# A two-layer mixer and feed-forward network on eight cores: first loads and constants in another order, and feed-forward groups in pieces between attention steps

## The chip, the cores and the metric

The kernel runs on the eight cores of one Trainium2 chip. The batch has eight sequences, and each core computes one of them from the first layer to the last; no core waits for another. The metric is the device time in microseconds of the slowest core. Each core has a matrix engine (TensorE, PE in the profile), a vector engine (VectorE, DVE), a scalar engine for activation functions (ScalarE, ACT), a general engine (GpSimd, POOL) and a queue engine (SyncE, SP). TensorE multiplies a stationary tile (`lhsT`, loaded as weights) with a moving tile (`rhs`) into a PSUM bank; PSUM has eight banks of 128 x 512 floats. The engines run by themselves and meet at semaphores.

## What is computed

Each of two layers has a mixing half and a feed-forward half, both with a root-mean-square norm before and after and a residual:

```python
h = rms_norm(x, pre_mix_norm[l])
z = h @ w_in[l]                                   # 1024 -> 1932, split into thirteen parts
mix = concat([y_conv, y_pool, y_sgu, y_nsa])      # four mixers, 256 columns each
x = x + rms_norm(mix @ w_out[l], post_mix_norm[l])
h = rms_norm(x, pre_ffn_norm[l])
f = square(relu(h @ ffn_w1[l]))                   # 1024 -> 4096
x = x + rms_norm(f @ ffn_w2[l], post_ffn_norm[l]) # 4096 -> 1024
```

A sequence has 2048 tokens of 1024 features. The four mixers are a gated causal convolution over 31 tokens with a layer norm and a SiLU; pooling over the last 2, 4, 8 and 16 tokens; a gate over chunks of 128 tokens; and an attention of four heads of 64 columns with three branches: over compressed blocks of keys, over the eight blocks of 64 keys that each token selects, and over a window of 512 keys. Queries and keys are rotated by their positions (`rope`, first 16 columns, eight frequencies), which the sine and cosine tables of the kernel hold. Everything is causal.

## The kernel before

A *unit* is one layer's work on 512 tokens: two layers of four groups make units 0 to 7 (`u`, with group `g = u % 4`). A unit's mixing half needs the keys and the last columns of the units before it in its layer; its feed-forward half needs its mixing half alone. So the feed-forward of unit `v = u - 1` runs beside the mixing of unit `u`: in `pe_program` and in the programs of the other engines there are two generators, `mixer()` and `feed()`, and `merged()` (line 62) writes their instructions into one order for each engine. A generator yields a time; the part with the smaller time comes next. This order is fixed when the program is built; at run time each engine goes through its own in order, and a wait holds everything behind it on that engine.

The times come from two plans. `mixer_plan(g)` (line 173) is a list of the mixing half's parts with a cost each, in about microseconds, and rows `None` for room in which the other generator's work may stand. `FFN` (line 190) is the feed-forward's list: 4.0 of room, 32 groups `w1` of 1.73, 64 groups `w2` of 0.865. `mt` and `ft` (lines 193 and 204) scale each plan to one unit of time, the mixing half beginning 0.12 ahead. So the two halves go forward side by side, in the proportion of their planned sums. Unit 0 has no feed-forward beside it before time 0.88, and after unit 7's mixing the last feed-forward stands alone.

The feed-forward's first product (line 943) makes each 128 x 512 tile of hidden features from eight matmuls, group `w1` number n into PSUM bank 4 + n % 4; ScalarE takes the relu out of the bank (line 1153) and VectorE squares it (line 1602). The second product (line 958) has groups `w2` of four matmuls. A group yields once, at its beginning, so the eight or four matmuls stand together.

The mixing half's parts in order, with TensorE's lines: transposes of the normalized tokens (`hT`, 691); projections by tokens `A` and `B` (707) and by features `feat` (727), with transposes of q and k (`qk`, 743) between; compression (`hid`, 767); compressed scores and values (`cq`, 788, and `cp`, 795); convolution (`conv`, 806); statistics, pooling, gate; then the attention steps `s` (lines 847 to 893); then the output projection (`out`, 917) and the transposes for the feed-forward (`hT2`, 925).

Step n of the attention steps issues the scores of one head against one tile of 128 keys (line 860 in the window branch, which comes first, 862 in the selected branch) and, LAG = 3 steps later, the product with the values (882). Scores alternate between two PSUM banks, so score n waits for the exponential n - 2 on ScalarE (line 1111). Heads go in pairs, and a pair's sum over all its key tiles stays in two banks; when the last values of a pair are added, VectorE scales them out (`head_out`, 1525 to 1538, the bank is free after 1535), and the first values of the next pair wait for that. `LAST[g][branch, pair]` is the last step of a pair. Group 0 has 32 steps, groups 1 to 3 have 64, 80 and 96. The engines have other work between the steps: ScalarE the squares for the next unit's norm (line 983, steps 2, 4, 6 and 8), POOL the Newton iterations for the convolution's layer norm (584 to 590), VectorE its scaling (`conv_scale`, 1508, at step 20), ScalarE then its tanh (1104, before the exponential of step 21) and VectorE its product (`conv_silu`, 1517, at step 23).

The start: SP's queue loads four tiles of x (`load_x`, 455) and then the broadcast parameters `bc` and `gpost`. ScalarE's queue loads positions, frequencies `invf`, columns `cols` and `invp`. POOL's queue loads an identity, waits for x tile 2 (line 596), and loads the projections' weights, constants, and later `w_out` (`load_wm`, 532, ordered by `wm_time`, 560). VectorE's `start()` (1182) clears buffers, waits for all of ScalarE's loads, and computes the rotation angles; then the first norm (1272). ScalarE waits for the clearing before its first square. After the gated features of the convolution are in `gT`, SP and POOL copy them into `RG` at 32 offsets (lines 486 and 630), and the convolution reads `RG`; it also waits for the first half of the compressed branch's output on VectorE (1454).

## Time and profile before

| | |
|---|---|
| time, median of 3 runs | 1800.48 us (1797.27 to 1924.66) |
| the profiled execution's own time | 1800.95 us |
| its span on the slowest core | 1799.8 us (cores: 1786.8 to 1799.8) |
| TensorE busy | 1588.7 us, 88% |
| VectorE, ScalarE, GpSimd busy | 821.7, 827.4, 459.6 us |
| first product, line 943 (2048 matmuls) | 489.6 us |
| second product, line 958 (2048 matmuls) | 492.3 us |
| software queue of POOL | 193.16 MB, 65.4% of the DMA engines' time |
| hardware queue of SP | 90.95 MB, 15.0% |

The span is the time from the first to the last instruction of one core in one profiled execution. Busy time is the union of an engine's instructions; matmuls overlap in their pipeline, so a mean duration of one (390 ns) is longer than the distance to the next.

### The profile page before, as it was taken

The numbers are of one execution on the slowest core, as the hardware profiler recorded it, in microseconds if no ns is written. First come the engines' busy times: TensorE is split into PE (matmuls) and PEld (weight loads), VectorE is DVE, ScalarE is ACT, GpSimd is POOL, SyncE is SP. The second block draws the span as 40 slices with busy tenths as digits, with TensorE's granted clock in tenths as the row PEclk, the third lists the DMA queues.
The fourth block names the chain that finished last, engine by engine and source line by source line (L and its number), as shares of the span: only waits on it lengthen the run. The fifth ranks groups of instructions, "written<-read, shape, count | busy, mean of one in ns | idle before, by whom it ended". The sixth has DMA issues, their size and how long they took to land.

```text
span 1799.8 us, 31960 instructions; the slowest of 8 cores (1786.8 to 1799.8 us)
## 1 busy us (share of the span) xinstructions
PE 1588.7 (88%) x10576; PEld 787.0 (44%) x10576; DVE 821.7 (46%) x1632; ACT 827.4 (46%) x1685; POOL 459.6 (26%) x825
## 2 busy tenths in 40 slices
PE   4657988999899997998989989898989989899898
PEld 2334435444454434544444534444444443454343
DVE  5545362456514574144554456345651456404422
ACT  3344345453654436544344444544365443564322
POOL 3330432132401414013241144112340141300110
PEclk9768999999999999999999999999999998999999
DMA  9924977799667897679958997879966889546995
GB/s 178 205 67 95 205 131 176 144 186 199 125 146 157 176 189 150 127 156 201 199 101 195 171 222 130 179 144 194 194 114 161 155 173 213 109 79 126 202 170 115
DMA packets 89711, 286.20 MB, mean 159 GB/s; under 512 B 14000, under 2 KB 18864, under 8 KB 89552
## 3 DMA queue, kind: packets, MB, share of 16 engines
q0 software_dynamic: 58928, 193.16, 65.4%
q1 hardware_dynamic: 30048, 90.95, 15.0%
q8 instruction: 89, 1.46, 0.3%
q14 instruction: 70, 0.57, 0.1%
q10 hardware_dynamic: 576, 0.06, 0.0%
HBM read 430.42 MB, written 33.55 MB: 258 GB/s over the span
## 4 chain that ended last, share of the span: by engine, by line
PE 71%; DVE 8%; issue 6%; DMA 6%; ACT 6%; POOL 2%; DVEq 0%; ACTq 0%; POOLq 0%
PE ps L943 21%; PE ps L958 21%; PE ps L917 6%; PE ps L707 5%; PE ps L862 3%; PE ps L882 3%; PE ps L727 2%; DMA wm<-w_feat 2%; PE ps L806 2%; PE ps L860 2%; ACT PT L1111 2%; DMA RG<-gT 1%; DMA wm<-cmp_w 1%; PE ps L691 1%; DVE RG L1535 1%
## 5 line engine op out<-in xcount | busy, mean ns | idle before, releaser
L943 PE MATMUL ps<-hT,ws 128*128 128x512 bf16 x2048 | 489.6, 390 | 5.9 <-DVE xf L1614 5.9
L958 PE MATMUL ps<-ws,fT 128*128 128x512 bf16 x2048 | 492.3, 379 | 1.3 <-DMA ws<-ffn_w 1.3
L667 POOL DMA_DIRECT2D ws<-ffn_w x256 | 139.1, 544 | 966.2 <-PE ps L958 562.9
L1111 ACT ACTIVATE PT<-ps 128x512 bf16<-128x512 f32 (+3 forms) x544 | 250.7, 495 | 186.5 <-PE ps L882 152.3
L1602 DVE TENSOR_TENSOR fT<-yb 128x512 bf16<-128x512 f32 x256 | 193.3, 764 | 268.3 <-ACT yb L1153 267.3
L943 PEld LDWEIGHTS ps<-hT,ws 128*128 128x128 bf16 x2048 | 194.7, 100 | 245.9 <-issue 40.3
L958 PEld LDWEIGHTS ps<-ws,fT 128*128 128x128 bf16 x2048 | 187.0, 98 | 192.8 <-issue 1.7
L1153 ACT ACTIVATE yb<-ps 128x512 f32<-128x512 f32 x256 | 152.7, 597 | 254.7 <-PE ps L943 241.4
L882 PE MATMUL ps<-vaug,PT 128*128 128x65 bf16 x1648 | 138.0, 195 | 27.2 <-DVE RG L1535 26.7
L882 PEld LDWEIGHTS ps<-vaug,PT 128*128 128x128 bf16 x1648 | 103.9, 99 | 83.4 <-issue 37.8
L727 PE MATMUL ps<-hT,wm 128*128 128x512 bf16 x504 | 120.8, 388 | 9.8 <-DMA wm<-w_feat 9.1
L862 PE MATMUL ps<-qx,kslc 96*128 96x512 bf16 (+3 forms) x320 | 109.2, 355 | 12.3 <-ACT PT L1111 12.2
L707 PE MATMUL ps<-wm,hT 128*128 128x396 bf16 (+1 forms) x512 | 96.3, 335 | 7.5 <-ACT hT L1006 6.6
L1529 DVE RECIPROCAL hden<-ps 128x8 f32<-128x8 f32 x32 | 6.6, 207 | 210.7 <-PE ps L882 210.7
L860 PE MATMUL ps<-qx,kwin 96*128 96x512 bf16 (+3 forms) x224 | 66.0, 307 | 38.2 <-ACT PT L1111 37.9
L727 PEld LDWEIGHTS ps<-hT,wm 128*128 128x128 bf16 x504 | 48.6, 99 | 73.6 <-issue 20.1
L707 PEld LDWEIGHTS ps<-wm,hT 128*128 128x128 bf16 x512 | 50.2, 99 | 50.5 <-issue 13.0
L630 POOL DMA_DIRECT2D RG<-gT x128 | 63.1, 509 | 25.7 <-DVE gT L1350 24.4
L1121 ACT ACTIVATE hT<-ps 128x1024 bf16<-128x1024 f32 x32 | 32.8, 1024 | 75.5 <-PE ps L917 75.4
L1236 DVE RECIPROCAL rsm<-stm 128x1 f32<-128x1 f32 x68 | 10.8, 159 | 123.3 <-ACT stm L971 123.3
L864 PE MATMUL ps<-tri,identb 128*128 128x128 bf16 x256 | 58.3, 229 | 0.0
L1163 ACT ACTIVATE junk<-ps 128x512 bf16<-128x512 f32 x64 | 38.6, 603 | 37.1 <-PE ps L958 37.1
(232 smaller groups left out, 1934.1 us busy)
## 6 DMA issues: line engine op xcount, KB each, us to landing
ws<-ffn_w POOLq DMA_DIRECT2D x256, 512.0 KB, 10.2
xm<-x SPq DMA_DIRECT2D x32, 512.0 KB, 11.7
wm<-w_out POOLq DMA_DIRECT2D x32, 512.0 KB, 20.2
x_d<-xm SPq DMA_DIRECT2D x32, 512.0 KB, 7.1
xf<-x_d SPq DMA_DIRECT2D x32, 512.0 KB, 20.8
xm<-x_d SPq DMA_DIRECT2D x32, 512.0 KB, 16.1
wm<-w_feat POOLq DMA_DIRECT2D x28, 512.0 KB, 11.4
x_d<-xf SPq DMA_DIRECT2D x16, 512.0 KB, 9.6
```

The lines of the kernel that those rows point to most:

```text
L667: dma(out=ws[:, n % NWS, :], in_=src).then_inc(*ws_in[n % NWS].inc(v, k))
L707: t = T.matmul(ps[:, i, 0:wid], lhsT=hT[:, c, i * 128:(i + 1) * 128], rhs=w, start=(c == 0), stop=(c == 7))
L727: t = T.matmul(ps[:, n % 4, :], lhsT=w, rhs=hT[:, c, :], start=(c == 0), stop=(c == 7))
L860: t = T.matmul(ps[:, n % 2, 0:ncol], lhsT=kwin[0:96, kt * 128:(kt + 1) * 128], rhs=qx[0:96, h, c0:c0 + ncol], start=True, stop=not (diag o ...
L862: t = T.matmul(ps[:, n % 2, 0:ncol], lhsT=kslc[0:96, kt * 128:(kt + 1) * 128], rhs=qx[0:96, h, c0:c0 + ncol], start=True, stop=not (diag o ...
L882: t = T.matmul(ps[:, 2 + h % 2, c0:c0 + 65], lhsT=PT[:, N % NPT, (qt - qlo) * 128:(qt - qlo + 1) * 128], rhs=vaug[:, kt, br, :], start=(fi ...
L917: t = T.matmul(ps[:, bank, :], lhsT=src[:, cc, i * 128:(i + 1) * 128], rhs=w, start=(c == 0), stop=(c == 7))
L943: t = T.matmul(ps[:, 4 + n % 4, :], lhsT=w, rhs=hT2[:, c, :], start=(c == 0), stop=(c == 7))
L958: t = T.matmul(ps[:, 4 + ti, :], lhsT=fT[:, s8 * 4 + c, ti * 128:(ti + 1) * 128], rhs=ws[:, slot, c * 512:(c + 1) * 512], start=(s8 == 0 a ...
L1111: A.activation(out=PT[:, N % NPT, 0:ncol], in_=ps[:, n % 2, 0:ncol], func=AF.Exp, scale=SCALE).then_inc(*act_p.inc(N))
L1153: A.activation(out=yb[:, n % 4, :], in_=ps[:, 4 + n % 4, :], func=AF.Relu).then_inc(*act_relu.inc(v, n))
L1602: V.tensor_tensor(fT[:, n, :], yb[:, n % 4, :], yb[:, n % 4, :], op=ALU.mult).then_inc(*dve_f.inc(v, n))
```

## The change

There are two parts.

At the start, the frequencies are written by eight memsets instead of loaded; the positions are loaded by SP ahead of x; the rotation angles wait for the positions alone. VectorE no longer clears all of `kslc` and `gT`, and clears parts of `kwin` and `qx` behind the first norm instead of before it; the wait for ScalarE's other two loads moves behind that too. ScalarE does one small root before its first square, which brings that function's table. `bc` is loaded behind the copies of `gT` and `gpost` at the first attention step. POOL starts the weights at x tile 1 instead of 2, and in unit 0 `w_out` is loaded at the time of `hid`, behind the copies of `gT`, instead of as soon as its buffers are free.

In all units, TensorE's feed-forward groups yield after every two matmuls, at shares of the group's planned time (`fp`), so that mixing parts can stand between them. The other engines' order of the feed-forward is as before. And `mixer_plan` has a row of room of 1.5 after step `LAST + LAG` of each head pair but the last, that is after the step in which the pair's last values are issued.

```diff
@@ -23,6 +23,7 @@
 SCALE = 0.125
 TWO_PI = 2.0 * math.pi
+INV_FREQ = [float(f) for f in (500000.0 ** (-np.arange(8, dtype=np.float32) * 2.0 / 16.0)).astype(np.float32)]
...
@@ -179,7 +178,11 @@
     rows += [(("conv", 0), 7.0), (("conv", 1), 7.0), (("sel", 0), 0.4), (None, 1.5), (("stat", 0), 0.5), (("stat", 1), 0.5)]
     rows += [(("pool", 0), 0.3), (("pool", 1), 0.3), (None, 1.5), (("sgu", 0), 1.7), (("sgu", 1), 1.7)]
-    rows += [(("s", n), 0.6) for n in range(ns + LAG)]
+    turns = {LAST[g][b] + LAG for b in LAST[g] if b != (0, 1)}
+    for n in range(ns + LAG):
+        rows.append((("s", n), 0.6))
+        if n in turns:
+            rows.append((None, 1.5))
     rows += [(None, 4.0), (("ot", 0), 0.6), (None, 1.0)]
     rows += [(("out", n), 1.75) for n in range(8)]
...
@@ -205,6 +208,11 @@
     b, e = (v + 1 if v else 0.88), v + 2
     return b + (e - b) * FFN.end[name, k] + 1e-4 * after if after else b + (e - b) * FFN.begin[name, k]
+
+
+def fp(v, name, k, share):
+
+    return ft(v, name, k) + share * (ft(v, name, k, 1) - ft(v, name, k))
...
@@ -470,11 +479,9 @@
             def mixer():
                 yield -1.0
+                dma(out=posi[:], in_=pos_d).then_inc(*pos_in.inc())
                 for i in range(4):
                     load_x(0, i, "n1")
-                dma(out=bc[:].rearrange("p a c -> p (a c)"), in_=P["sgu_ln"][0].partition_broadcast(128)).then_inc(*bc_in.inc(0))
-                for w in range(2):
-                    dma(out=gpost[:, w, :], in_=P["post"][0, w].partition_broadcast(128)).then_inc(*post_in[w].inc(0))
                 for u in range(NU):
                     g = u % NG
...
@@ -484,10 +491,16 @@
                             for b in range(2):
                                 dma(out=G[32 * s:32 * s + 32, 4 * ch + b, :], in_=gT[32 * b:32 * b + 32, ch, s:s + 540]).then_inc(*gcopy[ch].inc(u))
+                    if u == 0:
+                        dma(out=bc[:].rearrange("p a c -> p (a c)"), in_=P["sgu_ln"][0].partition_broadcast(128)).then_inc(*bc_in.inc(0))
                     if u < NU - 1:
                         yield mt(u, "cq", 0)
                         for i in range(4):
                             load_x(u + 1, i, "n1")
+                    if u == 0:
+                        yield mt(u, "s", 0)
+                        for w in range(2):
+                            dma(out=gpost[:, w, :], in_=P["post"][0, w].partition_broadcast(128)).then_inc(*post_in[w].inc(0))
                     if u == NG - 1:
                         yield mt(u, "sel", 0, 6)
...
@@ -561,6 +574,8 @@
                 if user(u, k) is None:
                     return -1.0
+                if u == 0:
+                    return mt(0, "hid", 0, 1)
                 uu, kk = user(u, k)
                 return mt(uu, *PIECES[kk], 1)
...
@@ -593,7 +608,7 @@
                 dma(out=identb[:], in_=C["c_ident"]).then_inc(*ident_in.inc())
 
-                q.wait_ge(*xm_in[2].at("n1", 0))
+                q.wait_ge(*xm_in[1].at("n1", 0))
                 for k in range(NWM):
                     load_wm(0, k)
...
@@ -939,6 +954,8 @@
                         q.wait_ge(*ws_in[slot].at(v, n // 2))
                         for c in range(8):
+                            if c in (2, 4, 6):
+                                yield fp(v, "w1", n, c / 8)
                             w = ws[:, slot, c * 256 + (n % 2) * 128:c * 256 + (n % 2 + 1) * 128]
                             t = T.matmul(ps[:, 4 + n % 4, :], lhsT=w, rhs=hT2[:, c, :], start=(c == 0), stop=(c == 7))
...
@@ -955,6 +972,8 @@
                                 q.wait_ge(*act_relu.at(v, 28 + ti))
                         for c in range(4):
+                            if c == 2:
+                                yield fp(v, "w2", place, 0.5)
                             t = T.matmul(ps[:, 4 + ti, :], lhsT=fT[:, s8 * 4 + c, ti * 128:(ti + 1) * 128], rhs=ws[:, slot, c * 512:(c + 1) * 512],
                                          start=(s8 == 0 and c == 0), stop=(s8 == 7 and c == 3))
...
@@ -984,11 +1003,10 @@
             def mixer():
                 yield -0.9
-                A.dma_start(out=posi[:], in_=pos_d).then_inc(*const_in.inc())
-                A.dma_start(out=invf[:], in_=C["c_invf"].partition_broadcast(128)).then_inc(*const_in.inc())
                 A.dma_start(out=cols[:].rearrange("p l c -> p (l c)"), in_=P["p_cols"]).then_inc(*const_in.inc())
                 A.dma_start(out=invp[:], in_=C["c_invpool"]).then_inc(*const_in.inc("all"))
                 q.wait_ge(*dve_const.at("zeros"))
+                A.activation(out=stf[:, 0:1], in_=epsb[:, 0:1], func=AF.Sqrt)
                 for i in range(4):
                     squares(0, i)
...
@@ -1181,23 +1199,22 @@
             def start():
                 V.memset(epsb[:], EPS)
-                V.memset(kslc[:], 0.0)
-                V.memset(kwin[64:96, :], 0.0)
-                V.memset(qx[64:96, :, :], 0.0)
+                for j in range(8):
+                    V.memset(invf[:, j:j + 1], INV_FREQ[j])
                 V.memset(vcmp[:], 0.0)
                 V.memset(onesb[:], 1.0)
-                V.memset(gT[:], 0.0)
+                V.memset(gT[:, :, 542:544], 0.0)
                 V.memset(poolh[:], 0.0)
                 V.memset(vaug[:, :, :, 64:65], 1.0).then_inc(*dve_const.inc("zeros"))
 
-                q.wait_ge(*const_in.at("all"))
+                q.wait_ge(*pos_in.at())
+                q.wait_ge(*dve_const.at("zeros"))
                 posf = tmpA[:, 1, 400:417]
                 ang = tmpA[:, 3, 0:136]
                 a2 = tmpA[:, 0, 0:272].rearrange("p (w n) -> p w n", w=2)
                 k2 = tmpA[:, 1, 0:272].rearrange("p (w n) -> p w n", w=2)
                 ki = tmpA[:, 2, 0:272].bitcast(I32).rearrange("p (w n) -> p w n", w=2)
                 ang2 = ang.unsqueeze(1).to_broadcast([128, 2, 136])
-                step(V.tensor_scalar(lnh[:], cols[:, :, 18:22], 0.5, None, op0=ALU.mult))
                 step(V.tensor_copy(posf, posi[:]))
                 after()
...
@@ -1271,6 +1288,10 @@
                     norm(0, "mix", i)
                     V.tensor_scalar(hn[:, i, :], xm[:, i, :], rsm[:, 0, i:i + 1], None, op0=ALU.mult).then_inc(*dve_hn.inc(0, "mix", i))
+                V.memset(kwin[64:96, :], 0.0)
+                V.memset(qx[64:96, :, :], 0.0)
+                q.wait_ge(*const_in.at("all"))
+                step(V.tensor_scalar(lnh[:], cols[:, :, 18:22], 0.5, None, op0=ALU.mult))
                 for u in range(NU):
                     l, g = divmod(u, NG)
```

In the two hunks left out, `c_invf` goes from the constants and a semaphore `pos_in` is added.

## Rows read from the trace of the kernel before

**Rows 1.** The page's chain that ended last, share of the span by engine.

```profile
PE 71%; DVE 8%; issue 6%; DMA 6%; ACT 6%; POOL 2%; DVEq 0%; ACTq 0%; POOLq 0%
```

**Rows 2.** TensorE's waits: line, releaser, us in total, times, longest us.

```profile
PE ps L860 <- ACT PT L1111: 37.9, 58, 2.4
PE ps L882 <- DVE RG L1535: 26.7, 24, 3.5
...
PE ps L743 <- DVE gT L1350: 15.2, 7, 4.3
```

**Rows 3.** Windows, units 1-7 summed: steps 0-2, 2-10, 10-18, 18-23, 23-last.

```profile
sum 9.63, PE 7.81 PEld 4.12 DVE 7.29 ACT 4.21 POOL 8.16; mean PE 1.12 PEld 0.59 DVE 1.04 ACT 0.60 POOL 1.17
...
sum 58.01, PE 44.50 PEld 24.54 DVE 18.50 ACT 53.08 POOL 50.94; mean PE 6.36 PEld 3.51 DVE 2.64 ACT 7.58 POOL 7.28
...
sum 49.50, PE 43.91 PEld 26.13 DVE 24.65 ACT 25.56 POOL 41.69; mean PE 6.27 PEld 3.73 DVE 3.52 ACT 3.65 POOL 5.96
...
sum 48.61, PE 26.32 PEld 13.99 DVE 36.23 ACT 22.80 POOL 27.11; mean PE 3.76 PEld 2.00 DVE 5.17 ACT 3.26 POOL 3.87
...
sum 297.08, PE 275.15 PEld 149.55 DVE 59.45 ACT 180.25 POOL 22.57; mean PE 39.31 PEld 21.36 DVE 8.49 ACT 25.75 POOL 3.22
```

**Rows 4.** Timeline, unit 3, steps 18 to 23: start us, us, instruction, [idle before <-releaser].

```profile
689.80 0.21 DVE L1529 RECIPROCAL hden<-ps 128x8 f32<-128x8 f32 x1 [1.14 <-PE ps L882]
...
691.22 0.19 PE L882 MATMUL ps<-vaug,PT 128*128 128x65 bf16 x1 [0.86 <-DVE RG L1535]
...
694.83 1.06 ACT L1104 ACTIVATE tmpA<-tmpA 128x1024 f32<-128x1024 f32 x1 [2.46 <-DVE tmpA L1514]
...
696.41 0.38 PE L860 MATMUL ps<-qx,kwin 96*128 96x512 bf16 x1 [2.31 <-ACT PT L1111]
```

**Rows 5.** The chain in order of time, 0 to 160: start us, us, what.

```profile
2.46 10.49 DMA invp<-c_invpool
...
26.27 12.44 PE ps L707 x64
...
46.16 3.11 POOL RG L630 x7
49.67 26.68 DMA RG<-gT
```

**Rows 6.** DMA issues, first 80 us; of x, its fourth: KB each, median us to landing.

```profile
wm<-w_out POOLq DMA_DIRECT2D x4, 512.0 KB, 29.6
...
RG<-gT POOLq DMA_DIRECT2D x16, 33.8 KB, 22.1
...
xm<-x SPq DMA_DIRECT2D x1, 512.0 KB, 10.3
```

**Rows 7.** Timeline of the start: VectorE and ScalarE up to the convolution.

```profile
3.82 1.76 DVE L1185 MEMSET kwin<- 32x2048 bf16 x1 [0.46 <-issue]
...
15.13 1.04 ACT L983 ACTIVATE hn<-xm 128x1024 bf16<-128x1024 f32 x1
...
16.35 0.29 ACT L971 ACTIVATE stm<-ssm,epsb 128x1 f32<-128x1 f32 x1
...
18.57 0.14 DVE L1236 RECIPROCAL rsm<-stm 128x1 f32<-128x1 f32 x1
...
71.31 1.29 DVE L1454 TENSOR_TENSOR oacc<-ps,cden 128x512 f32<-128x512 f32 x2 [0.48 <-DVE cden L1446]
```

**Rows 8.** Windows: units 3 and 7, steps 23 to last, with the granted clock (PEclk).

```profile
696.41:757.21 60.80, 55.78 (x497) 30.55 (x497) 10.58 (x18) 39.51 (x79) 5.62 (x11) 1.00 0.76 163
...
1555.05:1619.56 64.51, 59.14 (x496) 31.46 (x497) 9.16 (x16) 39.40 (x79) 4.22 (x8) 0.95 0.41 70
```

**Rows 9.** The chain in order of time: a first-product group behind narrow matmuls.

```profile
422.44 1.83 PE ps L943 x8
```

**Rows 10.** The page's groups of instructions: the exponential and the relu on ScalarE.

```profile
L1111 ACT ACTIVATE PT<-ps 128x512 bf16<-128x512 f32 (+3 forms) x544 | 250.7, 495 | 186.5 <-PE ps L882 152.3
...
L1153 ACT ACTIVATE yb<-ps 128x512 f32<-128x512 f32 x256 | 152.7, 597 | 254.7 <-PE ps L943 241.4
```

More of the change, by code:

```diff
@@ L105 @@
     "c_ident": [128, 128], "c_ebig": [32, S], "c_overlap": [128, 33], "c_sel": [128, 512], "c_tri": [128, 256],
[L106 removed]
+    "c_invpool": [128, 34],
 }
@@ L323, in build_program @@
         const_in = dma_signal("const_in")
+        pos_in = dma_signal("pos_in")
         ident_in = dma_signal("ident_in")
```

3 lines of the change are left out of this document (removed).

## Prediction

> **What bounds the kernel now.** The page's chain comes first [rows 1]: TensorE holds 71% of it, so the end is set by matmuls and by the gaps between them, and only gaps can be won, since the change removes no matmul. The list of TensorE's waits says where the gaps are [rows 2]: scores of the window branch that wait for an exponential (37.9 us), the first values of a head pair that wait for VectorE's output of the pair before (26.7), transposes of q and k that wait for the gated features (15.2).
>
> To see which of these can go, I cut the attention steps of units 1 to 7 into five stretches by step number and read the sums over the seven units [rows 3]. Elapsed less TensorE's busy time is 1.8 us for steps 0 to 2, 13.5 for 2 to 10, 5.6 for 10 to 18, 22.3 for 18 to 23 and 21.9 for the rest, 65.1 in all. In steps 2 to 10 ScalarE is busy 53.08 of 58.01 us (it has the next unit's squares there), so at most 4.9 of the 13.5 can be had. In steps 18 to 23 TensorE is busy 26.32 of 48.61 and VectorE 36.23. The timeline of one such stretch (unit 3) shows why [rows 4]: the pair's last values are done at 689.8, VectorE then writes the pair's output and the convolution's scaling, ScalarE's tanh waits for that until 694.83, and the exponentials stand behind the tanh, so that a score waits 2.31 us until 696.41.
>
> The start is read from the chain up to 160 us [rows 5]: the constants land at 12.95, the first projection starts at 26.27, and the convolution waits until 76.35 for the last copies of gT, issued by POOL from 46.16 on. Those sixteen copies of 33.8 KB take a median of 22.1 us to land, just behind four loads of w_out of 512 KB that take 29.6 [rows 6].
>
> **The change, part by part.** The profiled execution took 1800.95 us (span 1799.8 and 1.15 around it), which is the median of the runs shown, 1800.48, to 0.5 us; the sum is made against 1800.95.
>
> *Start, up to the first projection.* VectorE's constants no longer wait for four small loads on ScalarE's queue, and two large broadcasts leave the front of SP's queue. But VectorE's rope constants were only one of the things in the way. The last x tile lands 10.3 us after its issue, near 13 [rows 6]; its square starts at 15.13 and its root ends at 16.64, because ScalarE began late [rows 7]. Now ScalarE is ready before the tiles, and the fourth root ends 1.5 us after the tile. POOL now starts the weights when tile 1 has landed instead of tile 2, so the two queues share the engines sooner: between no delay and a delay of about 3 us for tile 3, which lands at 13 to 16. Root at 14.5 to 17.5, the normalized tile 1 us later, instead of 22.3 (four tiles from 18.57 on [rows 7]). That would be 4 to 7 us, but two memsets of 1.76 us each with gaps of 0.4 us [rows 7] now stand between the last normalized tile and VectorE's four copies of the transposes: 4.3 us given back. Then the wait for the constants, long landed. Left: 0 to 4 us, **I take 2**. The weights are issued one tile sooner (some 2.5 us, as four tiles land by 13), and 1.3 MB of broadcasts no longer share the engines with them, so they cover this shift.
>
> *The copies of gT.* w_out (2 MB) goes behind them on POOL's queue. Ahead of them are then only loads issued before the first projection; at the 29.6 us of rows 6 these have landed by 26.27 + 29.6 = 56, and the copies land near 60 instead of 76. Next in line is then the convolution's other condition, the compressed branch's output, whose first half is written by 71.31 + 1.29/2 = 71.95 [rows 7]. The convolution starts there instead of at 76.59 (0.24 behind the landing): **4.6 us**, and with the copies still late down to 2. w_out is now issued some 15 us later; the attention steps of unit 0, which come before its use, cover the 29.6 us that it takes, and so they do for the large broadcast on SP. The small one now stands behind sixteen copy issues; its user, the gating branch's scaling on VectorE, comes behind the compressed output, some 15 us later. From there to the end of unit 0 the work is the same.
>
> *Feed-forward in pieces of two matmuls.* A step is planned at 0.6; the planned sums are 124.6, 143.8, 153.4 and 163.0 for the four groups of a layer, and the feed-forward's is 114.7. So 0.6/163.0 x 114.7 = 0.42 us of feed-forward falls on a step, which is one piece of two matmuls (2 x 512 / 2.4 GHz = 0.43). Before, a group of eight (1.71 us) stood after every three or four steps with nothing in between; now there is one piece after nearly every step, and two scores of a bank are more than an exponential apart. Steps 0 to 2: 1.2 of 1.8. Steps 2 to 10: half of what ScalarE leaves, 2.5 of 4.9. Steps 10 to 18: 4 of 5.6.
>
> *Planned room of 1.5 at a change of pair.* The sums become 129.1 to 167.5, and between steps 18 and 23 stand 4.5/167.5 x 114.7 = 3.1 us of feed-forward instead of 3.0/163.0 x 114.7 = 2.1 (1.2 us more in the shortest group). The chain of rows 4 is VectorE's and ScalarE's and stays as long, so the stretch keeps its time and does 1.05 us more work, in seven units **7.4** of the 22.3. In the rest of the steps, room and pieces together: a change of pair costs 26.7/24 = 1.1 us in the mean [rows 2] (in rows 4 the first values come at 691.22, 1.4 us after the output begins), and 2.1/167.5 x 114.7 = 1.4 us of feed-forward now stand before it. I take 70% of 21.9, **15**; ends 8 and 20. Steps together 1.2 + 2.5 + 4 + 7.4 + 15 = **30**, from 19 to 42.
>
> *TensorE's clock.* In the last stretch of unit 7 the granted clock is 0.95 of 2.4 GHz in the mean [rows 8]: a tenth of 64.51 us at 1.2 GHz, 3.2 us lost, after gaps. Three of the seven such stretches have a dip, others are at 1.00. With smaller gaps: 0 to 8 us, **I take 3**.
>
> *What it costs.* No instruction is added except eight tiny memsets and one root. More changes between pieces and narrow matmuls (compressed scores and values): a group of eight after such a one takes 1.83 [rows 9] and not 8 x 512 / 2.4 GHz = 1.71, so 0.1 a time, in and out; four more places in seven units, 28 x 0.2 = 5.6; some of it falls into waits: **4**, from 0 to 6. At the seam between two units, the last pieces of the old feed-forward now come about one feature group later, and VectorE's residual with them, while the transposes of [rows 2] already wait 15.2 us behind it: **2**, from a gain of 3 to a loss of 10. More cover between the compressed values and the convolution: **+2**.
>
> Sum: 2 + 4.6 + 30 + 3 - 4 - 2 + 2 = 35.6; 1800.95 - 35.6 = 1765, and I write **1764**. The ends of the terms, not all at once, give 1748 to 1782 for this case.
>
> A rule of the Trainium skill speaks against the pieces: "TensorE: Matmul & The Clock Gate", section "A second HAM failure mode: psum-queue depth-cycling", says that a kernel that goes through the PSUM banks in turn makes TensorE pause between groups, and that the clock then swings between its two levels. The trace does not bear it out: in unit 3's last 60.80 us, where the second product already changes bank after every four matmuls, the granted clock is 1.00 [rows 8]. By the rule the sum would be that of the fourth rival.
>
> **Rivals.**
> 1. *More of it goes.* All that ScalarE leaves in steps 2 to 10 and nearly all else in the steps vanishes, and the dips of the clock too: 45 + 8 with the start's 6.6, less 4: 1745. For it: VectorE is idle for most of the last stretch (59.45 of 297.08 busy [rows 3]). Against: the chain of rows 4. Chance 0.16.
> 2. *The chains hold.* What steps 0 to 18 save is waited for again at the tanh, and only a third of the last stretch is won: 7.4 + 7, less 6 for places and seam, with the start's 6.6: 1786. For it: VectorE's 5.2 us a unit in steps 18 to 23 do not shrink. Chance 0.18.
> 3. *Slower: ScalarE's relu becomes late.* A group's last piece now ends where ScalarE's order has its relu; before, the group began where now its first piece does, and was done up to a step and a half ahead. The relu's mean is 597 ns, an exponential's 495 [rows 10]; the exponentials stand behind it. If the two pieces and two scores after it (about 1.4 us) do not cover relu, exponential and their signals (0.6 + 0.5 + 0.4), every group in the steps costs up to 0.6: some 10 groups in each of seven units, 42 us, against the start's 6.6 and half of the steps' 30 kept in vain: 1800.95 + 42 - 6.6 - 15 = 1821, from 1805 to 1850. It decides where that cover is under 1.5 us. Chance 0.06.
> 4. *The clock falls with the alternation.* All steps at the 0.95 of rows 8 instead of near 1.00: 5% of the 463 us of rows 3, 23 us: 1764 + 23 = 1787. Chance 0.03. This is what the section named above would make of the change.
> 5. *The change does not bring the copies forward:* POOL's earlier loads keep them until 74, and tile 3 is late: the start gives 1 instead of 6.6: 1770. Chance 0.03.
>
> **How the numbers follow.** Forecast 0.54, rivals 0.16, 0.18, 0.06, 0.03, 0.03. A measurement of this kernel can tell about 2% from no change, so faster means under 1764.5: half of the forecast's case and the first rival, 0.27 + 0.16 = 0.43. Slower means over 1836.5: half of the third rival, 0.03. The rest, 0.54, is within 2%. For 8 in 10 the range reaches from 1740, which leaves out the far end of rival 1, to 1790, which takes in rivals 2 and 4 and leaves out rival 3.
>
> **What would show it.** In the profile after: the convolution of unit 0 starts near 70 and is released by VectorE, no DMA; the score's wait for the tanh stays near 2 us in each unit while the waits of first values nearly go; idle in steps 2 to 10 stays above 8 us in seven units; the total of window scores waiting for exponentials falls from 37.9 to about 15. ScalarE's wait for the first product's relu far above its present total would be rival 3; dips of the clock inside the steps, rival 4. I am wrong in the main term if the last stretch keeps most of its 21.9 us, or if the first eight steps shrink though ScalarE was full.

## The result, and the profile after

The changed kernel took 1770.97 us (median of 4 runs, 1768.86 to 1776.35) against 1799.22 for the kernel before: a ratio of 0.985, with a 95% interval of 0.982 to 0.988. That is 28 us less; the interval leaves 1 out, but the change is smaller than the 2% that counts as faster here. The profiled execution took 1768.86 us, so 32.1 us of 1800.95 went, where the sum forecast 35.6 (written as 1764). Of four experiments below (both with the second product whole, the memsets alone, half of the residual) most executions had cores at a lower granted clock, so for these I quote the fastest time and spans of cores whose mean granted clock is 0.955 or more.

Two means recur below. The *best spans* are the shortest span of each core over all executions of a kernel, averaged over the eight cores. The *six cores* are those whose trace holds all 10576 matmul records; on the other two some 185 are missing, mostly of the two feed-forward products, and about 14 us of TensorE's work there look like idle time.

The chain that ended last (page of the changed kernel, share of the span by engine) looks as before [rows 1], with a third less of DMA:

```profile
PE 72%; DVE 9%; ACT 7%; issue 6%; DMA 4%; POOL 1%; DVEq 0%; ACTq 0%; SPq 0%; POOLq 0%
```

So the gaps have to be read again. TensorE's waits after (core 0; line, releaser, us in total, times, longest us):

```profile
PE ps L758 <- DVE gT L1371: 27.9, 6, 7.5
PE ps L875 <- ACT PT L1129: 26.2, 31, 3.0
...
PE ps L897 <- DVE RG L1556: 11.0, 11, 2.0
```

Against [rows 2], the window scores' wait for exponentials fell from 37.9 to 26.2 us and that of the first values from 26.7 to 11.0. The transposes of q and k, which wait for the gated features, went the other way, from 15.2 to 27.9, and now head the list. They stand at what I call the seam: the stretch of a unit's projections in which the last feed-forward groups of the unit before, and VectorE's residual for them, still run.

The same by stretch, units 1 to 7 summed (windows of the changed kernel): ahead of the steps (first transposes of a unit to its step 0), steps 0 to 2, 2 to 10, 10 to 18, 18 to 23, 23 to last.

```profile
sum 745.98, PE 677.26 PEld 319.71 DVE 415.54 ACT 292.68 POOL 200.81; mean PE 96.75 PEld 45.67 DVE 59.36 ACT 41.81 POOL 28.69
...
sum 7.49, PE 7.45 PEld 4.04 DVE 6.34 ACT 4.82 POOL 6.94; mean PE 1.06 PEld 0.58 DVE 0.91 ACT 0.69 POOL 0.99
...
sum 55.35, PE 46.94 PEld 21.41 DVE 21.84 ACT 53.97 POOL 49.14; mean PE 6.71 PEld 3.06 DVE 3.12 ACT 7.71 POOL 7.02
...
sum 41.23, PE 40.36 PEld 23.97 DVE 23.16 ACT 28.16 POOL 37.37; mean PE 5.77 PEld 3.42 DVE 3.31 ACT 4.02 POOL 5.34
...
sum 54.09, PE 33.66 PEld 16.75 DVE 39.24 ACT 26.89 POOL 34.96; mean PE 4.81 PEld 2.39 DVE 5.61 ACT 3.84 POOL 4.99
...
sum 280.91, PE 278.70 PEld 150.56 DVE 63.29 ACT 194.51 POOL 27.70; mean PE 39.81 PEld 21.51 DVE 9.04 ACT 27.79 POOL 3.96
```

And the stretch ahead of the steps in the kernel before, which [rows 3] leave out:

```profile
sum 745.42, PE 689.10 PEld 327.12 DVE 421.51 ACT 301.32 POOL 200.36; mean PE 98.44 PEld 46.73 DVE 60.22 ACT 43.05 POOL 28.62
```

Elapsed less TensorE's busy time in the five stretches of steps is now 0.0, 8.4, 0.9, 20.4 and 2.2: 32 us instead of 65.1. Ahead of the steps it grew from 56.3 to 68.7 (54.3 to 66.5 in the mean of the six cores), and behind a unit's last step from 22.3 to 25.8. The last stretch of steps is nearly without a gap; steps 18 to 23 kept theirs and became longer, 54.09 us for 48.61.

The start is read from the chain in order of time (start us, us, what):

```profile
16.23 1.76 DVE kwin L1291
18.37 1.76 DVE qx L1292
20.73 1.67 DVE hT L1322 x4
22.78 12.99 PE ps L722 x64
...
69.21 6.58 PE ps L821 x63
```

The first projection starts at 22.78 instead of 26.27 [rows 5], the convolution at 69.21 instead of 76.59, and no copy of gT stands ahead of it: POOL's sixteen land in 6.0 us where they took 22.1 [rows 6]. The convolution is released by VectorE's compressed output. Unit 1 begins at 150.1 instead of 156.8 us. The two memsets on the chain are the ones that the prediction took as given back.

On these two profiled cores the 32.0 us of the span add up as 6.7 in unit 0, and in units 1 to 7 33.2 of idle time in the steps, less 12.4 ahead of them and 3.5 behind the last step, and 8.0 of TensorE's busy time (1499.3 to 1491.3).

### The profile page after: what moved, and what is told of

It reads as the page before. It is cut to its first block, busy times and chain, and to the rows that moved or that the text cites. A ratio compares the mean times of both kernels' runs of the same rounds, so it can differ in the third digit from the quotient of the medians.

```text
span 1767.8 us, 31968 instructions; the slowest of 8 cores (1758.8 to 1767.8 us)
## 1 busy us (share of the span) xinstructions
PE 1584.1 (90%) x10576; PEld 774.4 (44%) x10576; DVE 821.4 (46%) x1639; ACT 841.3 (48%) x1684; POOL 463.8 (26%) x825
## 4 chain that ended last, share of the span: by engine, by line
PE 72%; DVE 9%; ACT 7%; issue 6%; DMA 4%; POOL 1%; DVEq 0%; ACTq 0%; SPq 0%; POOLq 0%
PE ps L977 21%; PE ps L960 21%; PE ps L932 5%; PE ps L742 5%; PE ps L722 4%; PE ps L877 3%; DMA wm<-w_feat 3%; PE ps L897 3%; PE ps L821 2%; PE ps L875 1%; PE ps L758 1%; PE ps L940 1%; PE ps L782 1%; ACT PT L1129 1%; PE ps L706 1%
## 5 line engine op out<-in xcount | busy, mean ns | idle before, releaser
L960 PE MATMUL ps<-hT,ws 128*128 128x512 bf16 x2048 | 518.4, 385 | 5.9 <-DVE xf L1635 5.9
L977 PE MATMUL ps<-ws,fT 128*128 128x512 bf16 x2048 | 517.0, 379 | 1.9 <-DMA ws<-ffn_w 1.9
L1129 ACT ACTIVATE PT<-ps 128x512 bf16<-128x512 f32 (+3 forms) x544 | 263.3, 496 | 122.1 <-PE ps L897 98.2
L1623 DVE TENSOR_TENSOR fT<-yb 128x512 bf16<-128x512 f32 x256 | 197.2, 779 | 266.9 <-ACT yb L1171 266.1
L1171 ACT ACTIVATE yb<-ps 128x512 f32<-128x512 f32 x256 | 153.0, 598 | 291.6 <-PE ps L960 286.9
L960 PEld LDWEIGHTS ps<-hT,ws 128*128 128x128 bf16 x2048 | 177.7, 98 | 190.4 <-issue 26.3
L977 PEld LDWEIGHTS ps<-ws,fT 128*128 128x128 bf16 x2048 | 177.4, 98 | 159.2 <-issue 2.8
L897 PEld LDWEIGHTS ps<-vaug,PT 128*128 128x128 bf16 x1648 | 108.9, 100 | 78.6 <-issue 21.9
L877 PE MATMUL ps<-qx,kslc 96*128 96x512 bf16 (+3 forms) x320 | 113.7, 356 | 4.2 <-ACT PT L1129 4.1
L875 PE MATMUL ps<-qx,kwin 96*128 96x512 bf16 (+3 forms) x224 | 70.2, 314 | 26.8 <-ACT PT L1129 26.2
L1253 DVE RECIPROCAL rsm<-stm 128x1 f32<-128x1 f32 x68 | 10.8, 159 | 128.9 <-ACT stm L990 128.9
```

Of the source, the lines that this page charges most:

```text
L875: t = T.matmul(ps[:, n % 2, 0:ncol], lhsT=kwin[0:96, kt * 128:(kt + 1) * 128], rhs=qx[0:96, h, c0:c0 + ncol], start=True, stop=not (diag o ...
L877: t = T.matmul(ps[:, n % 2, 0:ncol], lhsT=kslc[0:96, kt * 128:(kt + 1) * 128], rhs=qx[0:96, h, c0:c0 + ncol], start=True, stop=not (diag o ...
L897: t = T.matmul(ps[:, 2 + h % 2, c0:c0 + 65], lhsT=PT[:, N % NPT, (qt - qlo) * 128:(qt - qlo + 1) * 128], rhs=vaug[:, kt, br, :], start=(fi ...
L960: t = T.matmul(ps[:, 4 + n % 4, :], lhsT=w, rhs=hT2[:, c, :], start=(c == 0), stop=(c == 7))
L977: t = T.matmul(ps[:, 4 + ti, :], lhsT=fT[:, s8 * 4 + c, ti * 128:(ti + 1) * 128], rhs=ws[:, slot, c * 512:(c + 1) * 512], start=(s8 == 0 a ...
L1129: A.activation(out=PT[:, N % NPT, 0:ncol], in_=ps[:, n % 2, 0:ncol], func=AF.Exp, scale=SCALE).then_inc(*act_p.inc(N))
```

## The experiments

**Which part does what: the start alone.** Pieces and room taken out of the changed kernel.

```diff
-                            if c in (2, 4, 6):
-                                yield fp(v, "w1", n, c / 8)
...
-                            if c == 2:
-                                yield fp(v, "w2", place, 0.5)
...
-        if n in turns:
-            rows.append((None, 1.5))
```

> The new start alone, with whole feed-forward groups and no planned room. My theory: unit 0 keeps all that the changed kernel won there (156.8 to 150.1 us up to the first transposes of unit 1) and the units after it are as before: 1799 - 6.7 = 1792.5, from 1790 to 1795. Rival (an earlier unit 0 is waited for again later, at loads of weights): 1799, with the gain gone in units 1 to 7.

Fastest 1790.6 us against 1796.2 for the kernel before on the same chip, 5.6 less (ratio 0.994, 0.989 to 0.999). The waits in the steps are those of before (38.7 for the scores, 25.5 for the first values). The expectation was 1790 to 1795, so my theory held: what unit 0 gains is kept to the end.

**Pieces without room.** Only the two lines of the plan's room taken out.

```diff
-        if n in turns:
-            rows.append((None, 1.5))
```

> New start and pieces of two matmuls, no planned room at changes of head pair. My theory: the pieces take the waits for exponentials (scores' wait well under 37.9 us, near 26), the room takes those of first values, which then stay near 26.7; half of the 21 us between the start alone and the changed kernel: 1782, from 1777 to 1787. Rival A (pieces do it all, as something stands before every first value in any case): 1771 and first values near 11. Rival B (the room does it all): 1792.

Fastest 1779.8 us, 10.8 less than the start alone (ratio to the kernel before 0.991, 0.987 to 0.996). TensorE's waits in it:

```profile
PE ps L894 <- DVE RG L1553: 32.5, 24, 2.4
PE ps L872 <- ACT PT L1126: 25.3, 30, 3.6
```

The scores' wait is at its new level without any room. That of the first values did not stay near 26.7, as I had it, but is higher: it looks as if the pieces bring TensorE to the change of pair (from one pair of heads to the next) sooner, when VectorE is not ready.

**Room without pieces.** The yields between the pieces taken out, the room left in.

```diff
-                            if c in (2, 4, 6):
-                                yield fp(v, "w1", n, c / 8)
...
-                            if c == 2:
-                                yield fp(v, "w2", place, 0.5)
```

> New start and planned room, whole groups of eight and of four. My theory: the counterpart of the kernel without room: first values' wait falls to near 11 us, the scores' wait for exponentials stays near 37.9; 1783, from 1778 to 1788. Rival A (pieces do it all): 1792. Rival B (the room does it all): 1771. If each alone brings nearly the whole, the two win the same gaps.

Fastest 1789.4 us, only 1.2 less than the start alone (0.994, 0.988 to 0.999), though the wait of the first values is down to what it is in the changed kernel:

```profile
PE ps L875 <- ACT PT L1125: 38.7, 62, 2.4
PE ps L758 <- DVE gT L1367: 26.6, 7, 7.5
...
PE ps L897 <- DVE RG L1552: 11.1, 11, 2.0
```

So each part takes its own wait, as I had it, but the times don't add: 10.8 and 1.2 alone, 21.7 together (1790.6 to 1768.9). Two waits are a part of why. Alone, the room wins 14.4 us at the changes of pair (25.5 to 11.1) and hands back 9.8 at the seam between units, where the wait for gT goes from 16.8 (start alone) to 26.6. Alone, the pieces lose 7.0 at the changes of pair (25.5 to 32.5); with both, the room wins that too, 21.5 instead of 14.4.

The whole of units 1 to 7 shows that the clock is the other part. Start alone, pieces, room, both (windows on core 5 of each: us, TensorE busy, and after the other engines the granted clock, DMA share and GB/s):

```profile
146.97:1789.29 1642.32, 1499.54 (x9895) 739.16 (x9895) 739.53 (x1450) 765.20 (x1559) 407.14 (x728) 0.98 0.81 160
...
147.53:1777.54 1630.01, 1499.91 (x9895) 727.83 (x9895) 746.63 (x1450) 780.21 (x1559) 407.69 (x728) 0.97 0.81 161
...
149.92:1788.60 1638.68, 1504.46 (x9895) 743.03 (x9895) 739.31 (x1450) 761.59 (x1557) 409.83 (x728) 0.97 0.82 161
...
149.57:1765.60 1616.03, 1489.68 (x9895) 725.19 (x9895) 741.11 (x1450) 778.87 (x1557) 412.77 (x728) 0.98 0.83 163
```

In the mean of the six cores TensorE is idle for 138.6, 131.5, 134.7 and 124.7 us: 7.1 and 3.9 less alone, 13.9 less together, so the idle time nearly adds. Busy time does not: 1494.9, 1493.6, 1501.2 and 1491.2 us. TensorE stood at 1.2 GHz for 59, 68, 82 and 69 us of these, ahead of the steps for 41, 38, 62 and 53. So with the room alone the lower clock, most of it at the seam, eats what the idle time gives; why it is at 1.2 GHz for less time with both is not shown.

**The second product in whole groups.** Pieces in the first product only.

```diff
-                            if c == 2:
-                                yield fp(v, "w2", place, 0.5)
```

> As the changed kernel, but only the first product is in pieces, the second in whole groups of four. My theory: the second product stands in most of the attention steps, so the last stretch loses part of what it won (5 us) and the seam between units, whose shift comes from the plan's longer sum, keeps its wait of q and k transposes for the gated features (27.9): 1776, from 1772 to 1781. Rival (the halves of the second product make the seam late): that wait falls to near 15 us and the time to 1765.

Its times decide nothing (fastest 1782.0). Cores 0 to 3 span 1755.4 to 1758.7 us at their best, 1757.9 to 1766.5 in the changed kernel. The wait of q and k mostly stays (core 1; 29.2 on that core in the changed kernel):

```profile
PE ps L758 <- DVE gT L1369: 24.4, 7, 7.5
```

So the halves of the second product have at most a small share in the late seam. The last stretch is some 6 us longer without them (285.51 for 279.69 us in seven units, core 1 of both), the stretch ahead of the steps as much shorter (732.62 for 739.25): they are worth nothing that shows. The later run on another base, below, says the same.

**The two memsets.** They go behind unit 0's four copies.

```diff
-                V.memset(kwin[64:96, :], 0.0)
-                V.memset(qx[64:96, :, :], 0.0)
...
                     t.then_inc(*dve_hT.inc(u, "mix"))
+                    if u == 0:
+                        V.memset(kwin[64:96, :], 0.0)
+                        V.memset(qx[64:96, :, :], 0.0)
```

> As the changed kernel, with the two memsets of kwin and qx put behind VectorE's four copies of unit 0's transposes. My theory (these memsets, 2 x 1.76 us, stand on the path to the first projection): it starts near 19.5 instead of 22.78, when ScalarE's half of the copies is done, and the whole ends 2 to 3.5 us earlier, near 1766. Rival (the weights of the first projections, landing up to 27 us, take over): the first projection starts earlier and waits for a load later; the time stays within 1 us of the changed kernel's 1769.

On core 3 the first projection starts at 19.05 us (timeline: start us, us, instruction, [idle before <-releaser]) against 22.09 on that core in the changed kernel, now released by ScalarE; the first feature group follows at 32.15 for 34.70.

```profile
19.05 5.28 PE L722 MATMUL ps<-wm,hT 128*128 128x384 bf16 x16 [2.81 <-ACT hT L1024]
```

Unit 1 begins at 144.7 us in the mean of the eight cores, and at 147.2, 145.7 and 148.4 in the three kernels below that have the changed kernel's start (the residual, the tanh, the squares). The fastest time is 1773.6; the best spans have a mean of 1756.4 us, 4.7 under the changed kernel's 1761.1. But they come from eight executions and not four, which in the kernel before lowers such a mean by 1.5 to 2.8 us. The start is seen to be 1 to 4 us shorter, 3 on core 3; that the end keeps it is not shown beyond doubt.

**The tanh of the convolution.** ScalarE's tanh goes from ahead of step 21 to ahead of step 24, VectorE's product from step 23 to 27.

```diff
-                        if n == 21:
+                        if n == 24:
                             yield mt(u, "s", n - 1, 2)
...
-                        if n == 23:
+                        if n == 27:
                             yield mt(u, "s", n, 1)
                             conv_silu()
```

> As the changed kernel, with ScalarE's tanh of the convolution put ahead of step 24 instead of 21 and VectorE's product behind it at step 27 instead of 23. My theory (steps 18 to 23 are held by ScalarE, whose exponentials stand behind a tanh that waits for VectorE): TensorE's idle time in this stretch falls from 20.4 us in seven units to about 10 and 5 to 10 us of the time go, 1761. Rival (the stretch is VectorE's alone: output of the pair, then the convolution's scaling, and the values wait for it): idle stays near 20 us and the time at 1769.

This is what it moves, in the changed kernel (timeline, unit 3):

```profile
683.71 1.02 DVE L1535 TENSOR_SCALAR tmpA<-tmpA,lnh 128x512 f32<-128x512 f32 x2
...
684.83 1.06 ACT L1122 ACTIVATE tmpA<-tmpA 128x1024 f32<-128x1024 f32 x1 [2.12 <-DVE tmpA L1535]
...
686.89 0.58 PE L875 MATMUL ps<-qx,kwin 96*128 96x512 bf16 x1 [2.88 <-ACT PT L1129]
```

ScalarE stands idle for 2.12 us, exponentials behind it, until VectorE has scaled the convolution; TensorE then waits 2.88. With the tanh three steps later the fastest run took 1752.8 us, 16.1 less than the changed kernel, more than I had expected (5 to 10); the ratio to the kernel before is 0.976 (0.972 to 0.980). Steps 18 to 23 summed over seven units, and the scores' wait (core 2, mean granted clock 0.969):

```profile
sum 36.25, PE 32.50 PEld 17.10 DVE 30.29 ACT 20.27 POOL 26.97; mean PE 4.64 PEld 2.44 DVE 4.33 ACT 2.90 POOL 3.85
```

```profile
PE ps L875 <- ACT PT L1129: 12.9, 30, 1.1
```

Idle in the stretch is 3.75 us and not 20, the stretch 36 us long and not 54. The product had to move with the tanh, so VectorE has less to do in the stretch too; but of TensorE's waits on this core the one for the exponentials fell (27.2 to 12.9), and the one for VectorE's output did not (10.7 to 12.5). So the limit was ScalarE's order and not VectorE's work, and it was worth 16 us.

**The squares.** The next unit's four squares leave steps 2 to 10: two go behind the convolution's mean, two behind the pooled branch.

```diff
-                        if u < NU - 1 and N1 <= n < N1 + 8 and n % 2 == 0:
-                            yield nt(u + 1, n, 1)
-                            squares(u + 1, (n - N1) // 2)
...
+                    if u < NU - 1:
+                        squares(u + 1, 0)
+                        squares(u + 1, 1)
...
+                        if u < NU - 1:
+                            squares(u + 1, 2 + ch)
```

> As the changed kernel, with the next unit's four squares of ScalarE moved out of steps 2 to 10, two to the convolution's end and two behind the pooled branch. My theory (what is left in steps 2 to 10 is ScalarE's load of squares and exponentials): idle in these steps falls from 8.4 us in seven units to 3 or less, the window scores' wait for exponentials from 26.2 to about 15, and 5 us of the time go, 1764. Rival (the rest of the idle time is each exponential's own latency behind its score, or the load only moves into the stage before): idle there stays above 6 us, or the wait shows up ahead of the first score; 1769.

The theory was right on the cause, the rival on the time. Ahead of the steps, in steps 2 to 10 and from 18 to 23 (windows, seven units, core 1):

```profile
sum 745.29, PE 681.10 PEld 321.37 DVE 406.89 ACT 315.48 POOL 199.50; mean PE 97.30 PEld 45.91 DVE 58.13 ACT 45.07 POOL 28.50
...
sum 45.89, PE 44.00 PEld 23.46 DVE 28.14 ACT 33.33 POOL 40.98; mean PE 6.29 PEld 3.35 DVE 4.02 ACT 4.76 POOL 5.85
...
sum 57.38, PE 33.64 PEld 16.71 DVE 40.91 ACT 26.86 POOL 40.19; mean PE 4.81 PEld 2.39 DVE 5.84 ACT 3.84 POOL 5.74
```

Idle in steps 2 to 10 is 1.9 us, on core 1 of the changed kernel 8.45, so ScalarE's load was the limit there. It did not move ahead of the steps, which keep their idle time (64.2 for 63.85). But steps 18 to 23 take 57.38 us for 54.54, with 2.9 more idle, and the last stretch 286.27 for 279.69, of which TensorE stood at 1.2 GHz for 19 us instead of 7. So TensorE came to the tanh sooner, waited longer there (the scores' longest wait is 4.0 us for 2.9), and lost the rest to the clock behind it. Fastest 1771.7 us: no gain.

**The seam, first try.** VectorE's last feed-forward step goes 0.016 of a unit later in its order.

```diff
-                        yield ft(v, "w2", 60 + ti, 3)
+                        yield ft(v, "w2", 60 + ti, 3) + 0.016
```

> As the changed kernel, with VectorE's last step of the feed-forward (scaling and residual of the four tiles) put 0.016 of a unit, some 3.5 us, later in its order, so that the products of the gated features stand ahead of most of it. My theory (the seam costs because gT stands behind the residual on VectorE): the wait of q and k transposes for gT falls from 27.9 us to about 12, the time to 1759, from 1754 to 1764. Rival A (ScalarE's tanh of the gate, behind squares, roots and table loads, is what is late): the wait stays above 20 us, the time at 1769. Rival B (the delay is handed to the first groups of the next feed-forward, which wait for the residual, 5.9 us now): that wait grows by 8 us or more and the time stays.

In the changed kernel the seam of unit 3 runs like this (timeline):

```profile
596.30 0.29 ACT L1186 ACTIVATE stf<-stf,epsb 128x1 f32<-128x1 f32 x1
...
596.62 1.28 ACT L1049 ACT_TABLE_LOAD   x1
...
597.91 0.60 ACT L1049 ACTIVATE tmpA<-ps 128x512 f32<-128x512 f32 x1
...
600.11 0.68 DVE L1371 SCALAR_TENSOR_TENSOR gT<-tmpA,ps 128x512 bf16<-128x512 f32 x1
...
600.93 1.89 PE L758 MATMUL ps<-identb,PT 128*64 128x128 bf16 x16 [4.97 <-DVE gT L1371]
```

The second gate's tanh is done at 598.5; until 600.1 VectorE has a residual block, then gT. With the residual later (core 3):

```profile
PE ps L758 <- DVE gT L1371: 17.0, 7, 3.8
...
PE ps L960 <- DVE xf L1635: 9.8, 6, 2.5
...
PE ps L758 <- ACT tmpA L1049: 7.1, 4, 2.8
```

On core 3 of the changed kernel these three were 29.5, 5.9 and none. So 12 us less for VectorE, but 7.1 for ScalarE's tanh, right behind it, and 3.9 more in the next first product. Fastest 1775.8 us, 6.9 more than the changed kernel. My theory of 1759 failed: both rivals had a share, and a plain swap only hands the wait on.

**The seam, half of the residual.** Half of VectorE's last step is left out: 512 of the 1024 features get neither scaling nor residual.

```diff
-                        fstep(V.scalar_tensor_tensor(yb[:, ti, :], yb[:, ti, :], ...
...
-                        V.tensor_tensor(xf[:, ti, 0:512], yb[:, ti, :], xf[:, ti, 0:512], op=ALU.add).then_inc(...
```

> The changed kernel with half of VectorE's last step of the feed-forward left out (the first 512 of 1024 features get neither scaling nor residual), so each of its blocks takes some 1.6 us instead of 3.1. My theory (VectorE's load is what holds gT at the seam): the wait of q and k transposes falls from 27.9 us to 12 or less and the time by 8 to 18 us, to about 1757. Rival (ScalarE is right behind it: its tanh of the second gate ends after squares, roots and table loads): the wait for VectorE falls, but as much shows up as a wait for ScalarE or stays, and the time changes by under 5 us.

```profile
PE ps L758 <- DVE gT L1371: 17.6, 7, 5.0
```

Same wait of core 3 as above, 29.5 on that core in the changed kernel. It did not fall to 12, as I had it, but the time did as I had it: fastest 1758.4 (10.5 less), and a mean of the best spans of 1750.3 for 1761.1 (six executions for four). Ahead of the steps idle time is 53.6 us on core 3 for 63.8. This half of VectorE's load is worth some 10 us; whose the rest of the wait is, this run does not tell.

**Tanh and memsets together, and with the second product whole.** Two kernels, the second with the halves' yield also taken out.

> The changed kernel with both steps that helped: tanh ahead of step 24 with its product at step 27, and the two memsets behind unit 0's copies. If the two add up: 1753 (the least disturbed run with the tanh alone) less 2.5 to 4 us: 1750, from 1747 to 1754; ratio to the kernel before near 0.973. If the start's 3 us are waited for again in the later units: 1753 and 0.975.

> As the kernel with tanh and memsets moved, but the second product in whole groups of four. If its halves are worth what the last stretch keeps (elapsed 280.9 us with halves, 288.8 with whole groups in seven units): 4 to 8 us slower than that kernel. If the halves cost more at the seam than they bring in the steps, as the cores at full clock of the earlier run with whole groups suggest: 2 to 5 us faster, 1746.

The first took 1747.7 us at its fastest (0.975, 0.967 to 0.983). That is inside what I expected if the two add up (1747 to 1754), but its best spans have a mean of 1736.7 us, with the tanh alone 1737.5: that the two add up is not shown. The second took 1755.3 at its fastest and has best spans of 1736.5: whole groups or halves make no difference here either.

**The seam, the feed-forward ahead.** As the first of these two, with the mixer's order put a fiftieth of a unit back against the feed-forward's.

```diff
-    return u - 0.12 + (p.end[name, k] + 1e-4 * after if after else p.begin[name, k])
+    return u - 0.10 + (p.end[name, k] + 1e-4 * after if after else p.begin[name, k])
...
-    b, e = (v + 1 if v else 0.88), v + 2
+    b, e = (v + 1 if v else 0.90), v + 2
```

> As the kernel with tanh and memsets moved, and the feed-forward a fiftieth of a unit (4.6 us) further ahead of the mixer in every engine's order. My theory (the seam costs because the last groups of the second product and the residual behind them come late against the gated features): the wait of q and k transposes for gT falls from near 28 us to 10 or less, TensorE's idle time ahead of the steps by 10 to 15 us in seven units, the time by 8 to 14. Rival (the shift only moves the collision, to the projections ahead of the features or to the first groups of the next feed-forward): other waits grow by as much and the time stays within 3 us.

Fastest 1729.0 us, a ratio of 0.959 to the kernel before (0.952 to 0.966): faster than both kernels, and 18.7 less than its base (16.7 by the mean of the cores' best spans, 1720.0 for 1736.7). The transposes' wait for gT is gone from TensorE's list; what came in its place (core 3) is smaller:

```profile
PE ps L742 <- ACT gth L1037: 11.0, 8, 2.6
PE ps L742 <- DMA wm<-w_feat: 7.8, 2, 5.6
PE ps L742 <- ACT tmpA L1049: 5.9, 4, 2.8
```

My theory held, and the gain is larger than I had it (8 to 14). Two of these waits stood in the base too (w_feat 6.2, gth 4.0 on its core 3), and the scores' wait rose from 12.0 to 17.3. Ahead of the steps, elapsed less TensorE's busy time is 54.5 us in seven units for 65.3 (core 3 of both); steps 18 to 23 give 5.7 us back (41.84 long for 36.12). Units 1 to 7, base and this kernel (windows, core 1):

```profile
142.63:1737.40 1594.77, 1489.49 (x9895) 723.50 (x9895) 741.81 (x1450) 778.24 (x1557) 413.73 (x728) 0.98 0.84 165
...
142.50:1723.80 1581.30, 1483.63 (x9895) 721.64 (x9895) 741.69 (x1450) 785.61 (x1563) 408.92 (x728) 0.99 0.85 166
```

In the mean of the six cores they became 15.9 us shorter: 9.4 are idle time (107.1 to 97.7), 6.5 busy time (1489.0 to 1482.5), and TensorE stood at 1.2 GHz for 35 us instead of 63. So a part of the gain came with the clock; no run separates it from the idle time that it goes with. One seam in the changed kernel and the same one here (windows; the last three figures are granted clock, DMA share and GB/s):

```profile
590.00:610.00 20.00, 13.27 (x68) 6.82 (x67) 13.62 (x25) 9.99 (x20) 8.64 (x18) 0.83 0.57 100
```

```profile
570.00:590.00 20.00, 16.83 (x86) 7.30 (x85) 15.61 (x35) 13.79 (x28) 6.81 (x20) 0.91 0.77 194
```

The mean clock over the whole span is 0.971 to 0.976 on its eight cores (profiled run), for 0.961 to 0.964 in the changed kernel.

## Why the prediction was right, and where its steps were not

The time, 1771, lies 7 us above the forecast and inside the range. The mechanism of the steps was right; that the sum came so near is in part luck, since errors of its terms cancelled. It is also the time of the fifth rival (1770), but that rival's condition is not met: the copies landed in time, and the start gave 6.7.

- *Start* (2 + 4.6): 6.7 in unit 0, 5.6 to the end with the start alone. The convolution near 70 us, released by VectorE, came as told, and the memsets' price (4.3 given back) was measured at 3 on core 3.
- *Steps* (30): idle time fell by 33, elapsed time by 23.8, with 9.4 us more of TensorE's work inside. Steps 0 to 2 gave 1.8 of idle time for 1.2, 10 to 18 gave 4.7 for 4. Steps 2 to 10 gave 5.1 for 2.5, of which 2.7 are time and 2.4 added work: ScalarE is busy 53.97 of 55.35 us there, so nearly all that it left was had. The last stretch gave 19.7 for 15: the 1.4 us of feed-forward before a change of pair do cover its 1.1, and it takes both parts (21.5 to 14.4 with the room alone).
- *Steps 18 to 23* (7.4) is the step of the prediction that failed. The 7.3 us of added work are there (TensorE 33.66 for 26.32), but "the stretch keeps its time" did not hold: it took 5.5 us more, so 1.9 were won. And the chain was read as VectorE's and ScalarE's work, and the tanh's wait, told to stay near 2 us, was 2.88 in unit 3; the run with the tanh three steps later showed that its place in ScalarE's order made nearly all of it (idle 20.4 to 3.75).
- *The scores' wait* was to fall to about 15 and stopped at 26.2. What stayed was the tanh: without it 12.9.
- *The seam* (2, up to a loss of 10): 12.4 us more idle ahead of the steps, 12.2 in the mean of the six cores. The mechanism was named, its size was outside the bounds: I took the shift of one feature group as it stands on VectorE, and left out that ScalarE, with squares, roots and table loads for the same tiles, is late behind it (7.1 us where VectorE was freed), and that the clock falls in the wait. Another 3.5 us more idle behind the last step stand in no term.
- *Clock* (+3): nothing, the mean is 0.96 as before. In the last stretch of steps TensorE stood at 1.2 GHz for 11 us instead of 13.5, but ahead of the steps for 53 instead of 37 (units 1 to 7, six cores).
- *Places* (-4): not seen. TensorE's busy time in units 1 to 7, from the first transposes of unit 1 to the end, fell from 1499 to 1491 us (1497 to 1491 on the six cores); why it fell I did not settle.
- *More cover before the convolution* (+2): not seen either. Its wait for the compressed output went from 6.1 to 5.1, the next wait for VectorE's PT from 9.0 to 12.5.
- *Rivals.* ScalarE's relu did not become late: its wait for the first product did rise, from 241.4 to 286.9 us in total, but TensorE's waits in the steps fell. The rule of the Trainium skill, "TensorE: Matmul & The Clock Gate", section "A second HAM failure mode: psum-queue depth-cycling", would have the clock swing in the steps; no run here shows that. The changed kernel's cores are at 0.961 to 0.964, a little under the 0.962 to 0.968 of before, with dips at the seams, and the two dips of its profiled core inside the steps (units 2 and 3) stand at waits of 2.89 and 2.88 us for exponentials; the last experiment, with the same change of bank after every two matmuls, is at 0.971 to 0.976, above the kernel before.

## What to carry to other kernels

Before fine interleaving is priced, look for an in-order engine that waits inside the stretch: one instruction three steps too early in ScalarE's queue cost more (16 us) than all the room at the changes of pair brought alone (1 us). A longer plan shifts everything placed by its shares, so after such a change read the seams again, and move the two plans against each other before taking work apart. Test parts alone: gains need not add, here 11 and 1 alone against 22 together. And count the records before two traces are compared: a core that lacks 188 of 10576 matmuls shows some 14 us of idle time that is none (136.8 and 140.7 us on two cores of the changed kernel, 124.7 in the mean of the six).

## What the runs showed of the hardware that was not expected

A wait of some 5 us at the seam costs more than itself. In the changed kernel the granted clock averages 0.83 over the 20 us around unit 3's wait of 4.97 us (above); in the kernel before, where the transposes of the same seam waited 1.42 and 0.76 us, a window of the same length around it reads:

```profile
596.00:616.00 20.00, 17.67 (x98) 8.26 (x97) 15.76 (x31) 12.65 (x23) 11.45 (x29) 1.00 0.72 129
```

This is one seam; three others of the kernel before, with waits of 3.2 to 4.3 us, have a short dip each. The experiment with the feed-forward ahead gives the price: 9.4 us less idle time came with 28 us less at 1.2 GHz and 6.5 less of busy time.

The levels in the records of these two kernels are 2.4 and 1.2 GHz alone. In six of the variants pairs of cores have a third one, 0.81 of 2.4 GHz, for one or more stretches of some 160 us. With the second product whole, the same stretch on cores 4 and 1 (windows):

```profile
394.00:555.00 161.00, 156.76 (x999) 72.15 (x998) 66.68 (x114) 79.26 (x158) 36.68 (x55) 0.81 0.73 146
```

```profile
394.00:555.00 161.00, 153.44 (x1130) 75.40 (x1128) 76.90 (x135) 88.54 (x178) 40.44 (x63) 1.00 0.84 170
```

TensorE is busy throughout on both, and gets through 999 matmuls and 1130. What sets this off no run here shows.

ScalarE pays a table load of 1.28 us at each change between root and tanh at the seam. The Trainium skill ("ScalarE: Activation LUTs", section "What ACT_TABLE_LOAD costs") gives about 1283 ns for the load and another 1380 ns of draining with it. The load agrees; no drain of that length is seen here: the load starts at 596.62, 0.03 us after the root before it ends, and the tanh at 597.91, 0.01 us after its load ends.
